# First attention: the turned probabilities come from a product with a diagonal matrix

## The chip, the cores and the metric

The kernel runs on one core of a Trainium2 chip. The metric is the device time of one execution in microseconds (us). Runs of the kernel before took 1969.67 us in the median of three (1962.75 to 1970.55). A profile of one execution shows every instruction of the engines TensorE (PE, its weight loads PEld), VectorE (DVE), ScalarE (ACT), GpSimd (POOL) and of the queue that issues transfers (SP).

## The reference, cut to what matters

The program computes a block of two layers and then a second block, for 512 tokens of 1024 features, all in float32. The change touches only the neighbourhood attention of the very first layer. 512 tokens stand on a grid of 8 rows and 64 columns; there are 8 heads of 64 features, and 256 context tokens:

```python
def neighbourhood_attention(q, k, v, k_ctx, v_ctx, rpb):
    ...
    s_win = jnp.einsum('bhrqd,bhrjkd->bhrqjk', qg, kb).astype(jnp.float32) * scale + bias.astype(jnp.float32)
    s_win = jnp.where(col_mask[:, None, :], s_win, -jnp.inf)
    s_ctx = jnp.einsum('bhrqd,blhd->bhrql', qg, k_ctx).astype(jnp.float32) * scale
    p = jax.nn.softmax(jnp.concatenate([s_win, s_ctx], axis=-1), axis=-1)
    p_win = p[..., :wr * GRID_W].reshape(B, H, rows, GRID_W, wr, GRID_W).astype(v.dtype)
    p_ctx = p[..., wr * GRID_W:].astype(v.dtype)
    o = jnp.einsum('bhrqjk,bhrjkd->bhrqd', p_win, vb) + jnp.einsum('bhrql,blhd->bhrqd', p_ctx, v_ctx)
```

Each query row of the softmax is divided by its own sum; then the rows are multiplied by the values.

## The kernel before, in words

Most of the program is products of 512 tokens with blocks of weights, each done in three passes over high and low parts (lines 1116 to 1118). ScalarE rounds a block of weights to its high part (line 557), GpSimd subtracts to get the low part (line 1011), TensorE multiplies.

The first attention lies between the Fourier branch (line 1390) and the output projection. It runs over 16 items, `PAIRS`: 4 pairs of heads (`hp`) times 4 windows of 16 columns (`w`). The 16 columns times 8 rows of an item are its 128 queries and fill the partitions; its keys are 256 of the window and 256 of the context. Index `e` is the head of the pair. Every step of an item is done for both heads:

- `scores(i)`, TensorE, lines 1414 and 1417: two products for each head, 128 queries by 256 keys, into one bank per head.
- GpSimd, line 1065: the bias of the window plus the mask, into `tm`.
- `row_max(i)`, VectorE, line 1889: score plus bias into `sc`, and the row's extreme into `stat`.
- `exp(i)`, ScalarE, line 696: the exponential in place in `sc`, and the row's sum into `stat`.
- `normalise(i)`, VectorE, lines 1894 and 1898: the reciprocal of both sums (128x2), then one multiplication of 128x512 for each head, in place in `sc`, by the row's reciprocal. Each counts up `p_norm` by one.
- `turn(i)`, TensorE, line 1428: for each head four tiles of 128x128 of `sc` are transposed into bank 6 or 7. The tile of `sc` is loaded as the stationary operand, and the identity (`con`) moves. Head `e` waits for its own `p_norm` and for the copy out of its bank by ScalarE for item i-1.
- `copy_pt(i)`, ScalarE, line 704: the two banks to `pT`.
- `values(i)`, TensorE, line 1442: 8 products of `pT` with the values, 64 outputs wide, into bank 2 or 3.
- after each fourth item, `o_high` (ScalarE, line 710) and `o_low` (VectorE, line 1905) take the bank out into high and low parts.

Each engine has its own order, written out by hand, and semaphores between them. TensorE runs, in step i, `scores(i)`, `values(i-3)`, `turn(i-2)`:

```python
            for i in range(len(PAIRS) + 3):
                if i < len(PAIRS):
                    scores(i)
                if i >= 3:
                    values(i - 3)
                if 2 <= i < len(PAIRS) + 2:
                    turn(i - 2)
```

VectorE runs `row_max(i)`, `normalise(i-1)` in step i, ScalarE runs `copy_pt(i-2)`, `exp(i)`. `sc` has three places, `pT`, `tm` and `stat` two. Before `row_max(i)` VectorE waits until the turn of item i-3 has read its place in `sc`. SP issues two loads of modulation weights behind the last row maximum (line 476); no other transfer hangs on these steps.

Of the kernel before, what the change touches and what calls it, by code (L numbers as in the profile page):

```python
# [14 lines left out]
F32 = mybir.dt.float32  # L15
F32R = mybir.dt.float32r
ALU = mybir.AluOpType
# [3 lines left out]
P = 128  # L21
# [8 lines left out]
KB = 1024  # L30
# [39 lines left out]
def build_program(nc, t):  # L70
    es = ExitStack()
    with es:
        def sem(name):
            return es.enter_context(nc.semaphore(name))
# [3 lines left out]
        def at(name, shape, dt, offset):  # L78
            return nc.alloc_sbuf_tensor_at(name, shape, dt, offset=base + offset)
# [12 lines left out]
        A = o  # L92
# [10 lines left out]
        stat = at("stat", [P, 20, 2], F32, o); o += 160  # L103
# [25 lines left out]
        sc = at("sc", [P, 3, 2, S], F32, A + 68 * KB)  # L129
        pT = at("pT", [P, 2, 2, S], F32, A + 80 * KB)  # L130
        sq = at("sq", [P, 2, S], F32, A + 80 * KB)
        tt = at("tt", [P, 2, S], F32, A + 84 * KB)
        ysb = at("ysb", [P, 2, 4, P], F32, A + 80 * KB)
        cw = at("cw", [P, FG, 2 * P], F32, A + 84 * KB)

# [61 lines left out]
        bank = [nc.alloc_psum_tensor(f"bank{i}", [P, S], F32) for i in range(8)]  # L197
# [28 lines left out]
        tm_zero, tm_ready, s_full, smax, p_exp, p_recip, p_norm = (  # L226
            sem("tm_zero"), sem("tm_ready"), sem("s_full"), sem("smax"),
            sem("p_exp"), sem("p_recip"), sem("p_norm"))
        pt_full, pt_copied, o_full, o_hi, o_lo = sem("pt_full"), sem("pt_copied"), sem("o_full"), sem("o_hi"), sem("o_lo")
# [29 lines left out]
        ident = con[:, C_ID:C_ID + P]  # L259
# [853 lines left out]
        def _(pe):  # L1113
            def passes(out, ah_, al_, bh, bl, first, last):

                pe.matmul(out, ah_, bh, start=first, stop=False)  # L1116
                pe.matmul(out, ah_, bl, start=False, stop=False)  # L1117
                return pe.matmul(out, al_, bh, start=False, stop=last)  # L1118
# [220 lines left out]
            for b in range(2):  # L1339
                for a in range(2):  # L1340
                    tok = slice(P * a, P * a + P)
                    for k in range(KC):
                        last = passes(bank[4 + b][:, BC * a:BC * a + BC], uch[:, k, tok], ucl[:, k, tok], wh[:, b % 2, k, :], wl[:, b % 2, k, :], k == 0, k == KC - 1)
                last.then_inc(ctx_full, 1)
            for b in range(2, 8):
                if b < 4:
                    pe.wait_ge(ctx_free, b - 1)
                    for half in range(2):
                        w = slice(P * half, P * half + P)
                        for k in range(KC):  # L1350
                            if not half and k % 2 == 0:
                                pe.wait_ge(split_lo, lows(b, k // 2 + 1))
                            last = passes(bank[2 + b][:, L * half:L * half + L], wh[:, b % 2, k, w], wl[:, b % 2, k, w], uch[:, k, :], ucl[:, k, :], k == 0, k == KC - 1)
# [5 lines left out]
            for g in range(FG):  # L1359
                for a in range(2):  # L1360
                    last = pe.matmul(bank[4 + g // 2][:, 2 * P * (g % 2) + P * a:2 * P * (g % 2) + P * a + P], cs[:, P * a:P * a + P], w4[:, g, :], start=True, stop=True)
# [58 lines left out]
            def turn(i):  # L1420
                if i == 0:
                    pe.wait_ge(y_ready, FG)
                for e in range(2):
                    pe.wait_ge(p_norm, 2 * i + e + 1)
                    if i:
                        pe.wait_ge(pt_copied, 2 * (i - 1) + e + 1)
                    for c in range(4):
                        last = pe.transpose(bank[6 + e][:, P * c:P * c + P], sc[:, i % 3, e, P * c:P * c + P], ident)
                    last.then_inc(pt_full, 1)

            def values(i):
# [13 lines left out]
# [7 lines that stand above are left out]
# [286 lines left out]
        def _(dve):  # L1738
# [153 lines left out]
            def normalise(i):  # L1892
                dve.wait_ge(p_exp, 2 * i + 2)
                dve.reciprocal(stat[:, 9 + 10 * (i % 2), :], stat[:, 7 + 10 * (i % 2), :]).then_inc(p_recip, 1)
                dve.wait_ge(p_recip, i + 1)
                for e in range(2):
                    x = sc[:, i % 3, e, :]
                    dve.tensor_scalar(x, x, stat[:, 9 + 10 * (i % 2), e:e + 1], None, ALU.mult).then_inc(p_norm, 1)

            def o_low(hp):  # L1900
                dve.wait_ge(o_hi, hp + 1)
# [6 lines left out]
            for i in range(len(PAIRS) + 1):  # L1908
                if i < len(PAIRS):
                    row_max(i)  # L1910
                if i >= 1:
                    normalise(i - 1)
                if i >= 8 and i % 4 == 0:
                    o_low(i // 4 - 2)
# [499 lines left out]
```

## Time and profile before

| | |
|---|---|
| median of 3 runs (lowest, highest) | 1969.67 us (1962.75, 1970.55) |
| the profiled execution | 1971.28 us, its span 1969.5 us |
| TensorE busy | 1932.1 us, 98% of the span |
| VectorE busy | 967.1 us, 49% |
| ScalarE busy | 685.3 us, 35% |
| GpSimd busy | 944.7 us, 48% |
| granted TensorE clock, mean | 0.993 of full |

Times in the trace count from the start of the span. A row of the timeline merges neighbouring instructions of one line: start, length from the first start to the last end, engine, line, operation, output and inputs, the shape, and how many. The ends of matmuls are modelled. For a product the first name behind the arrow is the moving operand and the second the stationary one. What stands in brackets is the engine's idle time before the row and what ended it.

### The profile page before, as it was taken

To read this page: it belongs to the slowest core of one execution; us is meant where nothing else is said; L and a number is where in the kernel's file an instruction comes from. 1 tells how busy PE (TensorE), PEld (TensorE's weight loads), DVE (VectorE), ACT (ScalarE), POOL (GpSimd) and SP (SyncE) were. 2 spreads that over 40 slices of the span, in tenths; PEclk is the share of its full clock that TensorE was granted. 3 is DMA by queue.
4 is the path that set the end of the run, shared out by engine and by line. 5 is a ranking of instruction groups with operands and counts; after the bars stand their busy time and mean duration, and the time that the engine had idled before them with its cause. 6 is when DMAs were issued, how large, how long until landed. Compare 5 with 4: busy or idle time off the path is not lost. (4 is left out here: it accounts for less than half of the span.)

```text
span 1969.5 us, 25202 instructions
## 1 busy us (share of the span) xinstructions
PE 1932.1 (98%) x9932; PEld 1587.5 (81%) x9932; DVE 967.1 (49%) x1515; ACT 685.3 (35%) x907; POOL 944.7 (48%) x699
## 2 busy tenths in 40 slices
PE   7998999999999999999999999999999999999998
PEld 6875787888888888888888667888888888888886
DVE  4666849783755762232333562467654462222132
ACT  4232733121223432221233554456554342122222
POOL 3334365665656454545474213434444464545454
PEclk9999999999999999999999999999999999999999
DMA  8553133744542322222313012221212222232211
GB/s 328 189 171 136 44 150 130 276 171 149 192 153 82 147 86 99 93 107 85 107 64 135 24 42 102 86 85 66 86 65 86 107 86 107 86 107 86 107 64 43
DMA packets 42786, 223.11 MB, mean 113 GB/s; under 512 B 12737, under 2 KB 13249, under 8 KB 17345
## 3 DMA queue, kind: packets, MB, share of 16 engines
q1 hardware_dynamic: 42688, 221.77, 30.8%
q8 instruction: 67, 1.10, 0.2%
q14 instruction: 31, 0.25, 0.0%
HBM read 217.55 MB, written 2.10 MB: 112 GB/s over the span
## 5 line engine op out<-in xcount | busy, mean ns | idle before, releaser
L1011 POOL TENSOR_TENSOR wl<-raw,wh 128x512 fp32r<-128x512 f32 x611 | 862.3, 1442 | 955.1 <-ACT wh L557 842.1
L1116 PE MATMUL bank<-uh,wh 128*128 128x512 f32 x1416 | 564.6, 399 | 2.6 <-POOL wl L1011 2.2
L1118 PE MATMUL bank<-uh,wl 128*128 128x512 f32 x1416 | 552.7, 390 | 0.0
L1117 PE MATMUL bank<-ul,wh 128*128 128x512 f32 x1416 | 552.5, 390 | 0.0
L557 ACT ACTIVATE wh<-raw 128x2048 fp32r<-128x2048 f32 (+1 forms) x148 | 279.4, 1888 | 571.4 <-PE bank L1118 562.3
L1116 PE MATMUL bank<-ah,wh 128*128 128x512 f32 x848 | 331.2, 391 | 1.1 <-DVE al L1973 1.1
L1117 PE MATMUL bank<-al,wh 128*128 128x512 f32 x848 | 330.4, 390 | 0.0
L1118 PE MATMUL bank<-ah,wl 128*128 128x512 f32 x848 | 330.2, 389 | 0.0
L1116 PEld LDWEIGHTS bank<-uh,wh 128*128 128x128 f32 x1416 | 266.1, 188 | 69.0 <-issue 10.2
L1117 PEld LDWEIGHTS bank<-ul,wh 128*128 128x128 f32 x1416 | 266.3, 188 | 56.5 <-issue 3.6
L1118 PEld LDWEIGHTS bank<-uh,wl 128*128 128x128 f32 x1416 | 266.2, 188 | 56.2
L1116 PEld LDWEIGHTS bank<-ah,wh 128*128 128x128 f32 x848 | 159.3, 188 | 35.2 <-DVE al L1973 1.5
L1118 PEld LDWEIGHTS bank<-ah,wl 128*128 128x128 f32 x848 | 159.4, 188 | 33.4
L1117 PEld LDWEIGHTS bank<-al,wh 128*128 128x128 f32 x848 | 159.4, 188 | 32.6
L1924 DVE SCALAR_TENSOR_TENSOR h<-bank,modc,h 128x512 f32<-128x512 f32 x72 | 53.2, 750 | 241.2 <-PE bank L1118 241.2
L1820 DVE CUSTOM_DVE_ANT_0 mraw<-mraw,csilb 128x1024 f32<-128x1024 f32 x72 | 118.4, 1680 | 3.0 <-DMA mraw<-in_w_modr 2.9
L747 ACT ACTIVATE r<-bank 128x512 f32<-128x512 f32 x60 | 35.9, 599 | 225.8 <-PE bank L1118 208.4
L1969 DVE TENSOR_TENSOR v<-r 128x512 f32<-128x512 f32 x64 | 52.3, 817 | 102.4 <-ACT r L747 102.2
L1922 DVE TENSOR_TENSOR h<-bank,h 128x512 f32<-128x512 f32 x32 | 22.1, 692 | 129.5 <-PE bank L1118 129.5
L1973 DVE TENSOR_TENSOR al<-v,ah 128x512 fp32r<-128x512 f32 x64 | 57.0, 891 | 2.2
L2262 DVE TENSOR_TENSOR gz<-bank,gs 128x512 f32<-128x512 f32 x20 | 13.8, 692 | 86.1 <-ACT gs L985 86.1
L1116 PE MATMUL bank<-wh,uh 128*128 128x256 f32 (+1 forms) x192 | 54.8, 285 | 0.0
(285 smaller groups left out, 2117.5 us busy)
## 6 DMA issues: line engine op xcount, KB each, us to landing
raw<-in_w SPq DMA_DIRECT2D x64, 1024.0 KB, 4.8
mraw<-in_w_modr SPq DMA_DIRECT2D x36, 1024.0 KB, 4.8
raw<-in_w_gu SPq DMA_DIRECT2D x22, 1024.0 KB, 4.8
raw<-in_w_hg SPq DMA_DIRECT2D x16, 1024.0 KB, 4.8
raw<-in_w_in SPq DMA_DIRECT2D x8, 1024.0 KB, 9.5
modf<-in_w_modf SPq DMA_DIRECT2D x8, 1024.0 KB, 20.5
raw<-in_w_out SPq DMA_DIRECT2D x8, 1024.0 KB, 5.0
raw<-in_w_dn SPq DMA_DIRECT2D x8, 1024.0 KB, 4.8
```

Source lines behind the costliest of these rows:

```text
L557: act.activation(wh[:, slot, c:c + nk], raw[:, s, 0:nk], ACT.Copy).then_inc(split_hi, 4)
L747: act.activation(r1[:, m % 2], bank[bi][:], ACT.Relu).then_inc(bank_free[bi], 1)
L1011: pool.tensor_tensor(wl[:, slot, c + k:c + k + 2], raw[:, b % RAW, k:k + 2], f32(wh[:, slot, c + k:c + k + 2]), ALU.subtract).then_inc(spl ...
L1116: pe.matmul(out, ah_, bh, start=first, stop=False)
L1117: pe.matmul(out, ah_, bl, start=False, stop=False)
L1118: return pe.matmul(out, al_, bh, start=False, stop=last)
L1820: dve.tensor_tensor_reduce(part[:, a], part[:, a], csilb[:], 1.0, 0.0, ALU.mult, ALU.add, col[:, a:a + 1]).then_inc(mdot_done, 1)
L1922: ins = dve.tensor_tensor(h[:, m, :], bank[bi][:], h[:, m, :], ALU.add)
L1924: ins = dve.scalar_tensor_tensor(h[:, m, :], bank[bi][:], gate, h[:, m, :], ALU.mult, ALU.add)
L1969: dve.tensor_tensor(v1[:, m % 2], r1[:, m % 2], r1[:, m % 2], ALU.mult).then_inc(square_ready, 1)
L1973: dve.tensor_tensor(al[:, m], v1[:, m % 2], f32(ah[:, m]), ALU.subtract).then_inc(a_lo, 1)
L2262: dve.tensor_tensor(gz[:, half], tt[:, half] if n == 0 else bank[bi][:], gs[:, half], ALU.mult).then_inc(gz_ready, 1)
```

## The change

A new tile `diag` holds, for two items in turn and for both heads, a matrix of 128x128. VectorE no longer scales `sc`. It multiplies the identity by the reciprocal sums, both broadcast, in one operation of 128x2x128, and so writes two diagonal matrices. The turn is an ordinary product of the unscaled tile of `sc` (stationary) with the diagonal (moving): output row k, column q is the exponential of query q and key k times the reciprocal sum of q. VectorE waits before it writes `diag` for item i until the turn of item i-2 is done. `p_norm` goes up by two at once. `diag` lies at an offset of 28 KB, in a part of what `fT` held in the Fourier branch.

```diff
+        diag = at("diag", [P, 2, 2, P], F32, A + 28 * KB)
...
                     for c in range(4):
-                        last = pe.transpose(bank[6 + e][:, P * c:P * c + P], sc[:, i % 3, e, P * c:P * c + P], ident)
+                        last = pe.matmul(bank[6 + e][:, P * c:P * c + P], sc[:, i % 3, e, P * c:P * c + P], diag[:, i % 2, e, :], start=True, stop=True)
                     last.then_inc(pt_full, 1)
...
                 dve.wait_ge(p_recip, i + 1)
-                for e in range(2):
-                    x = sc[:, i % 3, e, :]
-                    dve.tensor_scalar(x, x, stat[:, 9 + 10 * (i % 2), e:e + 1], None, ALU.mult).then_inc(p_norm, 1)
+                if i >= 2:
+                    dve.wait_ge(pt_full, 2 * (i - 1))
+                share = stat[:, 9 + 10 * (i % 2), :].rearrange("p (a n) -> p a n", n=1).to_broadcast([P, 2, P])
+                dve.tensor_tensor(diag[:, i % 2], ident.rearrange("p (a n) -> p a n", a=1).to_broadcast([P, 2, P]), share, ALU.mult).then_inc(p_norm, 2)
```

## Rows read from the trace of the kernel before

**Rows 1.** The page's busy times: engine, us, share, instructions.
```profile
PE 1932.1 (98%) x9932; PEld 1587.5 (81%) x9932; DVE 967.1 (49%) x1515; ACT 685.3 (35%) x907; POOL 944.7 (48%) x699
```
**Rows 2.** By window: length, busy PE, PEld, DVE, ACT, POOL, clock, DMA share, GB/s.
```profile
213.03:240.00 26.97, 26.07 (x266) 20.08 (x264) 24.70 (x69) 22.11 (x55) 9.79 (x14) 1.00 0.03 5
```
**Rows 3.** Timeline of all engines, one item.
```profile
209.92 1.09 PE L1428 MATMUL bank<-con,sc 128*128 128x128 f32 x8
210.44 1.46 DVE L1898 TENSOR_SCALAR sc<-sc,stat 128x512 f32<-128x512 f32 x2
210.68 1.09 ACT L704 ACTIVATE pT<-bank 128x512 f32<-128x512 f32 x2 [0.63 <-PE bank L1428]
210.94 0.30 PEld L1414 LDWEIGHTS bank<-kT,qT 64*128 64x128 f32 x4 [0.17 <-issue]
210.94 0.70 PE L1414 MATMUL bank<-kT,qT 64*128 64x256 f32 x4
...
212.01 0.42 PEld L1442 LDWEIGHTS bank<-pT,vwin 128*64 128x64 f32 x8 [0.33 <-ACT pT L704]
212.01 0.66 PE L1442 MATMUL bank<-pT,vwin 128*64 128x128 f32 x8
212.13 0.69 DVE L1889 CUSTOM_DVE_ANT_0 sc<-bank,tm 128x512 f32<-128x512 f32 x1 [0.23 <-PE bank L1417]
...
213.03 1.09 PE L1428 MATMUL bank<-con,sc 128*128 128x128 f32 x8
```
**Rows 4.** Timeline: turns of items 8, 9 and 13, and item 8's copies.
```profile
222.37 1.09 PE L1428 MATMUL bank<-con,sc 128*128 128x128 f32 x8
...
223.41 1.08 ACT L704 ACTIVATE pT<-bank 128x512 f32<-128x512 f32 x2 [0.91 <-PE bank L1428]
...
225.66 1.10 PE L1428 MATMUL bank<-con,sc 128*128 128x128 f32 x8
...
238.11 1.09 PE L1428 MATMUL bank<-con,sc 128*128 128x128 f32 x8
```
**Rows 5.** Lines 1428, 1361 (durations min/median/max); timeline of 1361, 1647, 1378.
```profile
L1428 PE MATMUL bank<-con,sc x128: 272/273/331, 197.1 to 244.8; 128*128 128x128 f32 x128
...
L1361 PE MATMUL bank<-w,cs x16: 269/275/276, 164.6 to 166.3; 128*128 128x128 f32 x16
...
164.63 1.95 PE L1361 MATMUL bank<-w,cs 128*128 128x128 f32 x16
...
168.66 1.16 PE L1378 MATMUL bank<-cw,ff 128*128 128x128 f32 x8
...
1265.46 1.05 PE L1647 MATMUL bank<-ex 128*128 128x128 f32 x8
```
**Rows 6.** Timeline of the last items and the first product behind.
```profile
241.03 1.09 PE L1428 MATMUL bank<-con,sc 128*128 128x128 f32 x8
...
241.78 1.09 ACT L704 ACTIVATE pT<-bank 128x512 f32<-128x512 f32 x2
...
242.92 0.66 PE L1442 MATMUL bank<-pT,vwin 128*64 128x128 f32 x8 [0.80 <-ACT pT L704]
...
243.94 1.09 PE L1428 MATMUL bank<-con,sc 128*128 128x128 f32 x8
...
246.86 0.50 PE L1116 MATMUL bank<-uh,wh 128*128 128x512 f32 x1
```
**Rows 7.** Timeline of item 0: its turn, and the scores behind.
```profile
197.12 0.63 PE L1428 MATMUL bank<-con,sc 128*128 128x128 f32 x4 [0.82 <-DVE sc L1898]
...
198.49 0.70 PE L1414 MATMUL bank<-kT,qT 64*128 64x256 f32 x4
```
**Rows 8.** Groups of VectorE: busy us, mean ns, idle before.
```profile
L2181 DVE TENSOR_TENSOR ex<-cum 128x512 f32<-128x512 f32 x8 | 14.1, 1759 | 0.0
...
L2144 DVE TENSOR_TENSOR qb<-hq,ex 128x512 f32<-128x512 f32 x8 | 5.5, 685 | 0.0
...
L1905 DVE TENSOR_TENSOR ul<-bank,uh 128x128 fp32r<-128x128 f32 x16 | 3.5, 280 | 4.3 <-ACT uh L710 4.3
```

## The prediction

> **What bounds the kernel now.** I read the busy table first. TensorE is busy for 98% of the span [rows 1], so a microsecond added to its stream is a microsecond of the whole unless it falls into one of TensorE's few holes. So the next question is whether the first attention is such a hole. The sums by window say no for the part where all three products alternate: in 26.97 us TensorE is busy 26.07 us, VectorE 24.70, ScalarE 22.11, GpSimd 9.79, at a granted clock of 1.00 (2.4 GHz) [rows 2]. The 0.9 us missing is one gap at the window's end, of the kind that the last items have, 0.80 us ahead of their values, when no scores are left to fill it [rows 6]. VectorE at 92% is close behind, which tempts one to call it the bound; the timeline of one item decides that.
>
> One item (a pair of heads and a window of 16 columns) takes TensorE from 209.92 to 213.03, 3.11 us, in three phases: turn 1.02 us (209.92 to 210.94), scores 1.07 (to 212.01), values 1.02 (to 213.03) [rows 3]. No MATMUL row there has an idle entry; only the weight loads show one, 0.17 and 0.33 us, each beside running products. VectorE's scaling pair ends at 211.90, 1.1 us before the next turn needs it, and VectorE then waits 0.23 us for TensorE's scores. So VectorE follows TensorE and not the reverse. ScalarE starts to copy the turned tile 0.76 us after the turn begins (209.92 to 210.68), after an idle time of 0.63 us that TensorE ends, and is through at 211.77; the values start at 212.01. That is a second loop with only 0.24 us of slack. The turns of items 4 and 13 start at 209.92 and 238.11, 9 periods in 28.19 us: 3.11 each, but for one of 3.29 (222.37 to 225.66) [rows 3, 4].
>
> **The change part by part.** *The turn on TensorE, the main term.* Now a turn is 8 instructions, 128 in all for 16 items of 2 x 4 tiles [rows 5]. An ordinary product of two f32 operands stands in this trace as two instructions for each one in the code: the 8 products of line 1361 are 16 rows, while the 128 calls of transpose are 128 rows. So 128 rows become 256 (and 128 weight loads become 256). Price of one row, start to start, from groups that ran back to back: line 1361, (1.95 - 0.275) / 15 = 0.112 us; line 1647, (1.05 - 0.275) / 7 = 0.111; the turn today, (1.09 - 0.273) / 7 = 0.117 [rows 3, 5]. The two kinds of row cost nearly the same, so a turn goes from 8 x 0.117 = 0.94 to 16 x 0.111 = 1.78 us: +0.84. Eight rows more at the product's own 0.111 would be +0.89. I take 0.86. The upper bound is the slowest group of such rows, line 1378, (1.16 - 0.275) / 7 = 0.126, or 16 x 0.126 - 0.94 = +1.08. The lower bound is 0, if the product were issued as one row; no f32 product with a full tile in the trace is.
>
> Does anything hide this? The PE stream of an item would be 3.11 + 0.86 = 3.97 us, with no idle in it to take it up. The ScalarE loop is stretched too: a half of the turn ends at 7 x 0.111 + 0.275 = 1.05 us instead of 0.62, so copy one starts at 1.17 (with the 0.12 us or so seen today), copy two at 15 x 0.111 + 0.275 + 0.15 = 2.09, and it ends at 2.69. TensorE reaches the values at 1.88 + 1.07 = 2.95, so the slack remains 0.26 us, and TensorE stays the bound.
>
> *Items 1 to 12, with scores beside the turn:* 12 x 0.86 = 10.3 us. *Items 13 to 15, without scores:* here the period is 2.91 us (241.03 to 243.94), and the chain is turn, copies, values: the copies start at 241.78, end at 242.87, and the values start at 242.92 after 0.80 us of idle TensorE [rows 6]. In the new kernel the second copy ends at 2.69, the values start at 2.74 instead of 1.89: +0.85, three times, 2.6 us. That this idle time hides nothing is because the copies hang on the turn's own end; scores that once filled it are gone. *Item 0:* its turn starts at 197.12, held for 0.82 us by VectorE's scaling, and reaches the scores at 198.49, 1.37 us later, because its second half waited for the second scaling [rows 7]. Both halves are released together now, so it takes about 1.88 and adds 0.5 us if it starts as it does today.
>
> *VectorE.* Away go 32 scalings; in come 16 multiplications of 128x256 with two SBUF operands. The pair takes 1.46 us today beside GpSimd. No row shows this operation with this shape; the nearest are a multiply of two SBUF tiles of 128x512, 685 ns, and 128x128 at 280 ns from a bank, which puts 256 columns near 0.42 us. An upper bound is the slowest 128x512 with a broadcast operand, 1759 ns [rows 8]. VectorE's work per item is 24.70 x 3.11 / 26.97 = 2.85 us now [rows 2]; less 1.46 and with 0.42 that makes 1.81 us, at most 3.15, against 3.97 of TensorE: hidden either way. If it were not hidden each 0.1 us over would cost 1.6 us. What VectorE can give back is small. The one long period began with copies that start 1.04 us behind their turn instead of 0.76 (223.41 for the turn of 222.37) [rows 4]; I see no cause for it in VectorE's rows and count on it neither coming nor going (0.2 us). At item 0 a turn released earlier by VectorE would be worth up to 0.5 us, which I leave out because GpSimd runs beside it there and can hold up an operation on SBUF.
>
> *The new wait* (VectorE on the turn of item i-2 before it writes the diagonal of item i) stands behind the maxima of item i+1, and these wait for scores that TensorE issues after that turn. So it is always met when it is reached: 0. Nothing is queued behind it that would be late. The diagonal's place holds nothing else that is live then. No DMA is added or moved.
>
> *After the stage* TensorE goes straight into the output projection (246.86, [rows 6]); weights for it are already split, and ScalarE, GpSimd and VectorE take up their work there relative to the stage's end. I find nothing there that would absorb a later start.
>
> Sum: 0.5 + 10.3 + 2.6 = 13.4 us. The profiled execution took 1971.28 us (span 1969.5), which gives 1984.7. The median of the runs shown is 1969.67, 1.6 below that execution, so 1983 in terms of the median.
>
> One rule of the Trainium skill speaks for a worse result. The page "TensorE: Matmul & The Clock Gate", section Terms, states that the transpose mode of the loads and products on trn2 is four times faster for FP32. Here a transposed tile takes one row of 0.117 us and a product's two rows 0.22 us, a factor of 1.9, not 4. By that rule the turn would be 4 x 0.94 = 3.74 us, +2.8 each; the sum by it would be about +44 us. What supports the rows against it is that they are full 128x128 tiles with 128 moving columns at the same clock.
>
> **The rivals.**
> (a) *The product costs four times a transposed tile.* Operands from this place (a tile just written by ScalarE, a diagonal just written by VectorE) might run slower than lines 1361 and 1647. The place is the turn, the price 2.8 us per item from the first item, 15.6 times: 2014 us. Against it: line 1647 reads tiles just written by VectorE and costs 0.111. For it: no row. The rule above gives this number.
> (b) *Part of the growth hides in the weight loads' idle time.* They idle 0.17 + 0.33 us per item [rows 3]. If the extra loads ran there and the products closed up, 0.5 x 12 = 6 us come off: 1977, within the uncertainty. Against: the MATMUL rows have no idle time at all.
> (c) *VectorE is the bound, not slower than before.* Mechanism: 24.70 of 26.97 us busy, the scaling held up beside GpSimd; take 1.04 us (1.46 - 0.42) from its item and the period falls until ScalarE bounds it at 22.11 / 26.97 x 3.11 = 2.55 us, 12 x 0.56 = 6.7 us off: 1963. This needs the turn to cost no more than today, one row per product. It decides only below that point, since at two rows TensorE's stream alone is 3.97. VectorE's wait for TensorE in each item speaks against it. If one row is issued and VectorE is no bound, the result is 1969.
> (d) *The copies become the bound.* The long period shows what that looks like: a copy 0.28 us late cost 0.18. Should every new turn's last copy come 0.28 us later than I have it, the price is 12 x 0.18 = 2.2 us, so 1985.
>
> **How the numbers follow.** Main case 0.79 (with (d) inside its range), (b) 0.08, (c) with the one-row form 0.05, (a) 0.05, the rest 0.03 for price surprises in between. A difference under 0.5% (9.8 us) can't be told from none here; the three runs themselves span 7.8 us. The main case's own range is 1979 (lower price, runs that fall low) to 1989 (0.126 us per row: 15 x 1.08 + 0.6 = 16.8, and 2 more). For 8 in 10, with (b) partly in, 1976 to 1991. Slower by over 0.5% (above 1979.5): 0.84; within: 0.13, mostly (b) and (c); faster: 0.03.
>
> **What would show it.** In the changed profile: 256 rows of TensorE at the turn's line where 128 were, 16 in about 1.95 us (first start to last end); a period of 3.97 us; no idle entry before the products of items 1 to 12; the copies of one item no longer a pair back to back but 0.9 us apart; VectorE near 1.8 us busy for each item with idle time ended by TensorE; the output projection starting 13 us later, and the same distance from there to the end. I am wrong if the rows are 128, if the period is not TensorE's sum of phases, or if the distance behind the stage changes by more than 2 us.

## The result and the profile after

| | before | after |
|---|---|---|
| first set, 6 runs each, median (lowest, highest) | 1967.76 us (1962.75, 1970.55) | 1979.78 us (1977.68, 1982.90) |
| ratio, 95% interval | | 1.0061 (1.0050 to 1.0073) |
| second set, on one chip, 23 and 6 runs | 1969.54 us (1963.13, 1974.38) | 1980.80 us (1977.60, 1982.45) |
| ratio, 95% interval | | 1.0063 (1.0049 to 1.0077) |
| profiled execution, its span | 1971.28, 1969.5 us | 1980.05, 1978.2 us |
| first turn to output projection | 49.74 us | 64.17 us |

The change costs 12 us, 0.6%. The stage that it touches, from the start of the first turn to the first product of the output projection, grew by 14.43 us; why the total shows less is taken up below.

Where [rows 1] had 9932 products of TensorE the page after has 10060, 128 more; all of them are at the turn's line, which has 256 rows where it had 128. The sums by window of items 4 to 11 (length, busy PE, PEld, DVE, ACT, POOL, clock, DMA share, GB/s) answer to [rows 2]:

```profile
PE 1941.7 (98%) x10060; PEld 1599.2 (81%) x10060; DVE 961.3 (49%) x1499; ACT 686.9 (35%) x907; POOL 945.5 (48%) x699
...
211.03:243.59 32.56, 32.56 (x322) 27.23 (x320) 20.67 (x57) 21.69 (x51) 11.20 (x16) 1.00 0.01 2
```

TensorE is busy for all of the 32.56 us of eight items, 4.07 each. VectorE fell from 92% of the window to 63%, 2.58 us an item (20.67 / 8), and ScalarE from 82% to 67%. One item, in the timeline of all engines, to be laid beside [rows 3]:

```profile
206.97 2.05 PE L1429 MATMUL bank<-diag,sc 128*128 128x128 f32 x16
...
207.54 1.00 DVE L1900 TENSOR_TENSOR diag<-con,stat 128x256 f32<-128x256 f32 x1
208.22 0.60 ACT L705 ACTIVATE pT<-bank 128x512 f32<-128x512 f32 x1 [1.24 <-PE bank L1429]
...
208.95 0.70 PE L1415 MATMUL bank<-kT,qT 64*128 64x256 f32 x4
209.05 0.60 ACT L705 ACTIVATE pT<-bank 128x512 f32<-128x512 f32 x1 [0.24 <-PE bank L1429]
...
210.01 0.42 PEld L1443 LDWEIGHTS bank<-pT,vwin 128*64 128x64 f32 x8 [0.33 <-ACT pT L705]
210.01 0.66 PE L1443 MATMUL bank<-pT,vwin 128*64 128x128 f32 x8
210.13 0.69 DVE L1890 CUSTOM_DVE_ANT_0 sc<-bank,tm 128x512 f32<-128x512 f32 x1 [1.59 <-PE bank L1418]
...
211.03 2.05 PE L1429 MATMUL bank<-diag,sc 128*128 128x128 f32 x16
```

The turn takes 1.98 us instead of 1.02 (206.97 to 208.95); scores (1.06) and values (1.02) are as they were. The copies are two rows now, 0.83 us apart, and ScalarE waits for TensorE ahead of each. VectorE waits 1.59 us for the scores here, where it waited 0.23. The first item and the last ones (timeline of TensorE, to [rows 6, 7]):

```profile
194.78 2.02 PE L1429 MATMUL bank<-diag,sc 128*128 128x128 f32 x16 [0.81 <-DVE diag L1900]
196.74 0.70 PE L1415 MATMUL bank<-kT,qT 64*128 64x256 f32 x4
...
251.43 2.05 PE L1429 MATMUL bank<-diag,sc 128*128 128x128 f32 x16
254.17 0.66 PE L1443 MATMUL bank<-pT,vwin 128*64 128x128 f32 x8 [0.69 <-ACT pT L705]
255.19 2.05 PE L1429 MATMUL bank<-diag,sc 128*128 128x128 f32 x16
...
258.95 0.50 PE L1117 MATMUL bank<-uh,wh 128*128 128x512 f32 x1
```

Item 0 takes 1.96 us up to the scores instead of 1.37; a late item 3.76 instead of 2.91. The growth adds up: 0.59 + 12 x 0.96 - 0.18 + 3 x 0.85 = 14.5, the 14.43 measured. The 0.18 is the one period of 3.29 in [rows 4], which has no counterpart. What began it is still there: item 8's turn starts at 227.31, and its copies (timeline of ScalarE) come 1.54 us behind it, together, where other items have 1.25.

```profile
228.85 1.15 ACT L705 ACTIVATE pT<-bank 128x512 f32<-128x512 f32 x2 [1.51 <-PE bank L1429]
```

They end at 230.00, before TensorE is through with the longer turn and the scores (3.04 us behind the turn's start, 230.35), so the lateness is hidden now. Why item 8's copies are late in both kernels stays open.

### The profile page after: what moved, and what is told of

It is laid out like the page before. It is cut to its first block and busy times, and to the rows that moved or that the text cites. A ratio compares the mean times of both kernels' runs of the same rounds, so it can differ in the third digit from the quotient of the medians.

```text
span 1978.2 us, 25458 instructions
## 1 busy us (share of the span) xinstructions
PE 1941.7 (98%) x10060; PEld 1599.2 (81%) x10060; DVE 961.3 (49%) x1499; ACT 686.9 (35%) x907; POOL 945.5 (48%) x699
## 3 DMA queue, kind: packets, MB, share of 16 engines
q8 instruction: 68, 1.11, 0.2%
## 5 line engine op out<-in xcount | busy, mean ns | idle before, releaser
L2264 DVE TENSOR_TENSOR gz<-bank,gs 128x512 f32<-128x512 f32 x20 | 13.8, 692 | 86.1 <-ACT gs L986 86.1
```

## The experiments

The first four are compared with the same 23 runs of the kernel before, the others with 13 more, median 1968.22 us.

**The changed kernel again.** No edit.

> The changed kernel once more, to size the whole against the stage. Theory T (TensorE is the bound and pays for the rows): turns of 16 rows, periods of 4.07 us, the stage from the first turn to the output projection 64.2 us against 49.7, and a total 14.4 us above the kernel before when the half-clock stretches outside the stage are equal on both sides; the six runs so far gave 12.0. Rival R (part of the growth is given back behind the stage): the distance from the output projection to the end is again about 3.4 us shorter than before even with equal clock stretches, and the total stays at 11 to 12 us.

1980.80 us, ratio 1.0063 (1.0049 to 1.0077). The stage took 64.16 us (turn at 196.97, output projection at 261.13). Call what lies between the first product of the output projection and the end of the span the distance. It is 1719.3 us here, as in the first profile of this kernel, and 1722.6 in the kernel before: shorter by 3.4 us. But the granted clock is not equal. The sums by window of the kernel before show where it is below full:

```profile
1080.00:1100.00 20.00, 18.95 (x122) 14.96 (x120) 7.69 (x31) 7.02 (x17) 4.99 (x4) 0.91 0.29 106
1180.00:1200.00 20.00, 18.38 (x113) 13.64 (x112) 8.66 (x27) 11.03 (x23) 5.78 (x6) 0.91 0.21 68
1955.00:1969.00 14.00, 6.87 (x49) 5.59 (x47) 7.00 (x10) 1.00 (x2) 0.00 (x0) 0.77 0.40 150
```

and those of the changed kernel (its first profile), where two of the three are absent and the last nearly so, with one elsewhere:

```profile
340.00:350.00 10.00, 8.86 (x32) 7.17 (x33) 9.83 (x12) 2.99 (x3) 6.89 (x5) 0.83 0.53 205
1080.00:1100.00 20.00, 19.78 (x137) 18.08 (x135) 0.11 (x1) 3.28 (x4) 5.46 (x5) 1.00 0.29 106
1180.00:1200.00 20.00, 18.49 (x124) 12.62 (x122) 13.58 (x51) 11.98 (x36) 4.97 (x4) 1.00 0.00 1
1965.00:1978.00 13.00, 5.07 (x48) 3.82 (x46) 7.00 (x10) 1.00 (x2) 0.00 (x0) 0.97 0.43 161
```

A loss of 0.09 over 20 us is 1.8 us of full clock. The kernel before has two such stretches and one of 0.23 x 14 = 3.2 us, about half of it behind TensorE's last product; the changed kernel has one of 0.17 x 10 = 1.7, at 340, where VectorE is busy for 9.83 of 10 us. Two of the experiments below have other stretches (first diag_only, then product_only):

```profile
1080.00:1100.00 20.00, 18.95 (x121) 15.02 (x121) 7.53 (x30) 6.87 (x16) 5.00 (x4) 0.91 0.29 106
1180.00:1200.00 20.00, 18.29 (x118) 13.54 (x117) 8.82 (x29) 11.15 (x24) 6.55 (x6) 1.00 0.22 68
1950.00:1967.00 17.00, 9.29 (x66) 7.34 (x64) 7.69 (x11) 2.30 (x5) 2.58 (x2) 0.98 0.33 123
...
1095.00:1115.00 20.00, 18.95 (x121) 15.46 (x121) 6.56 (x28) 6.53 (x15) 5.32 (x5) 0.91 0.30 105
1195.00:1220.00 25.00, 23.38 (x139) 17.78 (x140) 9.91 (x30) 12.28 (x27) 8.16 (x7) 0.93 0.26 83
```

With only the stretch near 1100 the distance is 1720.5 (diag_only), with those near 1100 and 1200 it is 1721.75 (product_only), with the last one too 1722.6 (the kernel before). So the first two cost about 1.2 us each and the last 0.9, against the 1719.3 of the changed kernel. Other profiles test this. The kernels one_row and tail_copies have a stretch between 320 and 340, the one near 1190 and the last one: 1719.3 + 1.2 + 0.9 = 1721.4, and both measure 1721.4. A third, transpose_twice, has only the one near 1100 and measures 1720.4, as diag_only does, though its stage is 13 us longer. And product_only has the changed kernel's stage of 64.16 us with a distance that is 2.5 us longer, so it is not the longer stage that shortens the distance. I find nothing of the growth given back by the work behind the stage. Rival R falls, although its numbers came (3.4 us shorter again, a total up by 11.3): they came without the equal clock that it supposed. Theory T's 14.4 for the total is not seen directly either.

The mean granted clock of each timed run is known as well. The 12 runs of the changed kernel in both sets have 0.9961 on the average, the 23 of the kernel before 0.9948. Where the clock is the same the two kernels stand 13.9 us apart at 0.995 (3 runs before, 2 after), 13.8 at 0.996 (1 and 3), 14.0 at 0.997 (5 and 3) and 14.7 at 0.998 (2 and 2), though 11.8 at 0.994 (6 and 2). One straight slope of time on clock through all 35 runs puts the difference at equal clock at 13.6 us (95% interval 12.9 to 14.2). So a better clock in the changed kernel's runs covers most of what the total lacks; some 0.8 us to the stage's 14.4 is left without an account.

**The product alone.**

```diff
-    last = pe.transpose(bank[6 + e][...], sc[:, i % 3, e, P * c:P * c + P], ident)
+    last = pe.matmul(bank[6 + e][...], sc[:, i % 3, e, P * c:P * c + P], ident, start=True, stop=True)
```

> The kernel before, with the eight transposes of a turn replaced by ordinary products with the identity; VectorE scales as before. Theory T: the whole loss sits here: 256 rows, turn phase 1.98 us instead of 1.02, period 4.07, total as the changed kernel's within 1.5 us. Rival V (VectorE's part of the change costs or gives something): it stands several us from the changed kernel, lower if the diagonal costs, higher if freeing VectorE was worth something.

1982.26 us, ratio 1.0066 (1.0051 to 1.0081). Timeline of TensorE:

```profile
198.99 2.02 PE L1428 MATMUL bank<-con,sc 128*128 128x128 f32 x16 [0.83 <-DVE sc L1898]
...
211.17 2.05 PE L1428 MATMUL bank<-con,sc 128*128 128x128 f32 x16
213.15 0.70 PE L1414 MATMUL bank<-kT,qT 64*128 64x256 f32 x4
215.24 2.05 PE L1428 MATMUL bank<-con,sc 128*128 128x128 f32 x16
...
263.15 0.50 PE L1116 MATMUL bank<-uh,wh 128*128 128x512 f32 x1
```

The same turn of 1.98 us, the same period of 4.07, and a stage of 64.16 us with the scaling still on VectorE. The total is 1.5 us above the changed kernel's, just inside what I expected; at equal clock, by the slope above, it is 13.3 us over the kernel before against the changed kernel's 13.6. The whole loss is this one call.

**VectorE's part alone.** The changed kernel with the call of `pe.transpose` by `ident` put back.

> The changed kernel with the transposes by the identity kept: VectorE builds the diagonals and no longer scales, and the diagonals are not used, so the probabilities go unnormalised into the values. Theory T: period 3.11 as before, total within 1 us of the kernel before (the one long period of 3.29 and item 0 may give 0.2 to 0.5). Rival (c), VectorE was the bound: the period falls to about 2.55 and the total by 6.7 us.

1968.13 us, ratio 1.0001 (0.9990 to 1.0013). TensorE's turns:

```profile
213.16 1.09 PE L1429 MATMUL bank<-con,sc 128*128 128x128 f32 x8
...
216.28 1.09 PE L1429 MATMUL bank<-con,sc 128*128 128x128 f32 x8
...
222.50 1.09 PE L1429 MATMUL bank<-con,sc 128*128 128x128 f32 x8
...
225.79 1.09 PE L1429 MATMUL bank<-con,sc 128*128 128x128 f32 x8
```

3.11 as before, and the one long period of 3.29 is there as well, so it was not VectorE's scaling. The stage took 49.35 us (197.63 to 246.98), 0.4 less, all of it at item 0. Rival (c) falls: an engine at 92% was not the bound. It was close to being it, closer than the 92% says, which is the mean of a window whose end has less work for VectorE. In the kernel before VectorE's row maxima start like this:

```profile
203.34 0.68 DVE L1889 CUSTOM_DVE_ANT_0 sc<-bank,tm 128x512 f32<-128x512 f32 x1
...
206.13 0.68 DVE L1889 CUSTOM_DVE_ANT_0 sc<-bank,tm 128x512 f32<-128x512 f32 x1
```

No idle time stands between them: a round takes VectorE 2.79 us, and every fourth item adds about 0.8 for the subtractions of line 1905. That is 2.99 us an item on the average against TensorE's 3.11. Only in the rounds in which VectorE has caught up does it wait for TensorE, as in [rows 3].

**One row for each product.**

```diff
-    diag = at("diag", [P, 2, 2, P], F32, A + 28 * KB)
+    diag = at("diag", [P, 2, 2, P], F32R, A + 28 * KB)
+    scr = at("scr", [P, 3, 2, S], F32R, A + 68 * KB)
...
-    act.activation(x, x, ACT.Exp, ...)
+    act.activation(scr[:, i % 3, e, :], x, ACT.Exp, ...)
...
-    last = pe.matmul(bank[6 + e][...], sc[...], diag[:, i % 2, e, :], start=True, stop=True)
+    last = pe.matmul(bank[6 + e][...], scr[...], diag[:, i % 2, e, :], start=True, stop=True)
```

> The changed kernel with the exponentials and the diagonals written as fp32r, so that the turn's product has operands of that type. Theory T (the price is one row for each product of a full tile): 128 rows again, start to start 0.112 us as all rows of 128 columns show, turn phase about 1.07 us, period 3.15 to 3.2, total 0 to 1.5 us above the kernel before. Rival S (a product is dearer than a transposed tile whatever the number of rows): the period stays near 4.07 and the total 12 to 14 us up. Rival (c): below 3.11.

1968.79 us, ratio 0.9995 (0.9981 to 1.0009): as fast as the kernel before, 12 us faster than the changed one.

```profile
207.34 1.11 PE L1430 MATMUL bank<-diag,scr 128*128 128x128 f32 x8
...
210.47 1.11 PE L1430 MATMUL bank<-diag,scr 128*128 128x128 f32 x8
```

The operands are written as fp32r here, so this is a test of the price and not the same arithmetic. The period is 3.13 us, a little below what I expected: a row costs (1.11 - 0.275) / 7 = 0.119 from start to start by the way of [rows 5], against 0.117 for a transposed tile. The stage is 51.12 us, 1.4 longer than before, of which 1.2 lie at item 0, where the granted clock was down to 0.50 (198 to 200 us). That the product is dear here because it is issued twice is shown, together with the next experiment.

**Transposed twice.**

```diff
+    pe.transpose(bank[6 + e][...], sc[:, i % 3, e, P * c:P * c + P], ident)
     last = pe.transpose(bank[6 + e][...], sc[:, i % 3, e, P * c:P * c + P], ident)
```

> The kernel before, with every tile transposed twice into the same place: 16 rows a turn, all of the cheap kind. It tells the number of rows from the kind of row. If the number is the price (theory T): 8 more rows at the 0.109 us from start to start that transposes show, period 3.11 + 0.87 = 3.98 us, stage (first turn to output projection) about 13 us longer than before. If what costs is that they are products with their slower weight loads (rival K): period far below 3.98, near 3.11.

1981.99 us, ratio 1.0073 (1.0056 to 1.0090). The scores (timeline of TensorE) follow at the period:

```profile
206.17 0.70 PE L1414 MATMUL bank<-kT,qT 64*128 64x256 f32 x4
...
210.16 0.70 PE L1414 MATMUL bank<-kT,qT 64*128 64x256 f32 x4
```

3.99 us, and the stage 62.83 us (196.33 to 259.16), 13.1 longer than before. Eight extra rows of the cheap kind cost 0.87 of the 0.96 us that the change costs. Rival K falls; the kind of row is worth the other 0.09.

**Diagonals built three and seven times.** VectorE's multiplication runs two or six times more, each behind the one before:

```diff
+    for r in range(2):        # 6 in the second kernel
+        dve.tensor_tensor(diag[:, i % 2], ...).then_inc(p_pre, 1)
+        dve.wait_ge(p_pre, 2 * i + r + 1)
     dve.tensor_tensor(diag[:, i % 2], ...).then_inc(p_norm, 2)
```

> The changed kernel with VectorE building each pair of diagonals three times over, one behind the other: VectorE gets about 1 us more work per item (2 x 0.43 and a wait each), 2.6 to 3.5 us of 4.07. Theory T: it has the room, the period stays 4.07 and the total within 1 us of the changed kernel. Rival V (VectorE or its turn behind GpSimd is already part of the 4.07): the period grows by 0.3 us or more, the total by 4 us or more.

> The same with seven builds: VectorE would need 2.6 + 6 x 0.48 = 5.5 us per item, more than TensorE's 4.07. If the reading of VectorE's slack (1.5 us per item) is right, the period becomes VectorE's, about 5.5 us, and TensorE shows idle time ended by VectorE's diagonal or row maximum in every item. If the period stays near 4.07 the busy times of VectorE do not mean what I take them to mean.

Three builds: the turns stand at 211.16, 215.23, 219.30, a period of 4.07 with no idle entry, as expected. But the total is 1985.01 us, ratio 1.0088 (1.0072 to 1.0105), some 4 us above the changed kernel; that part of the expectation was wrong. TensorE idles 2.22 us for the first diagonals where it idled 0.81, which makes 1.4 us ahead of the stage. The stage is 67.03 us (196.12 to 263.15), 2.9 longer, and all of it lies between the turns of items 0 and 1, in windows where the granted clock is 0.50 and 0.72: 2.0 and 1.1 us of full clock lost. Together that is the 4 us.

```profile
196.12 3.75 PE L1430 MATMUL bank<-diag,sc 128*128 128x128 f32 x16 [2.22 <-DVE diag L1904]
...
196.00:200.00 4.00, 3.88 (x18) 3.69 (x20) 2.95 (x8) 0.69 (x2) 1.65 (x2) 0.50 0.01 2
200.00:204.00 4.00, 4.00 (x32) 3.01 (x33) 2.00 (x7) 1.91 (x5) 1.29 (x2) 0.72 0.02 4
```

Seven builds (one run, 2001.49 us), turns of items 3 and 4:

```profile
215.06 2.05 PE L1430 MATMUL bank<-diag,sc 128*128 128x128 f32 x16 [0.85 <-DVE diag L1904]
220.05 2.05 PE L1430 MATMUL bank<-diag,sc 128*128 128x128 f32 x16 [0.85 <-DVE diag L1904]
```

Here VectorE is the bound: a period of 4.99 us (5.79 in the two where its subtractions of line 1911 fall), and idle time of TensorE that VectorE ends. It is less than the 5.5 expected: the seven builds took 3.58 us and not 1.00 + 6 x 0.48 = 3.88, and the 2.6 held a share of the subtractions that most items do not have. This is what a VectorE bound looks like; neither kernel of the change shows it.

**Copies of the late items shared.** The kernel before, with VectorE taking the second copy of items 13 to 15.

```diff
+    def copy_second(i):
+        dve.wait_ge(o_full, i - 1)
+        dve.wait_ge(pt_full, 2 * i + 2)
+        dve.tensor_copy(pT[:, i % 2, 1, :], bank[7][:]).then_inc(pt_copied, 1)
```

> The kernel before, with VectorE taking the second of the two copies out of the banks for items 13 to 15, where TensorE idles 0.80 us each. Theory T (there the chain is turn, copies, values): each of the three periods loses about 0.4 us, 2.91 to 2.5, the stage 1.2 us, too little for the total to tell (0.06%). Rival: the copies on two engines do not overlap or VectorE comes late, and the periods stay at 2.91.

1967.92 us, ratio 0.9999 (0.9989 to 1.0010), and the stage 50.30 us, 0.6 longer than before: my expectation was wrong.

```profile
238.85 1.09 PE L1428 MATMUL bank<-con,sc 128*128 128x128 f32 x8
...
240.35 0.68 DVE L1911 COPY pT<-bank 128x512 f32<-128x512 f32 x1
241.09 0.66 PE L1442 MATMUL bank<-pT,vwin 128*64 128x128 f32 x8 [1.15 <-DVE pT L1911]
...
242.12 1.09 PE L1428 MATMUL bank<-con,sc 128*128 128x128 f32 x8
```

In item 14, shown here, VectorE reaches the copy only after the scaling and the subtractions that stand ahead of it, and takes 0.68 us for it. The values wait 1.15 us, not 0.80, and the period is 3.27; the other two are 3.08 and 2.97. The last one shows that there was nothing to gain: VectorE was idle, yet its copy began 1.20 us behind the turn's start (243.32 for 242.12), when the second half of the turn was done, about when ScalarE's second copy begins.

## Why the prediction was right

- **The bound.** Right. TensorE's stream, phase after phase, set the period before and after; freeing VectorE gave 0.4 us (diag_only), and building the diagonals three times left the period alone. The argument was weaker than it read. VectorE does not wait for TensorE "in each item": of the 13 pairs of row maxima that start between 200 and 238 us only four show such a wait, and VectorE's margin was 0.12 us an item. Also the 0.9 us missing in [rows 2] are not one gap: 0.80 are the gap of item 13, and 0.10 fall in the long period.
- **The number of rows.** Right, 256, and shown to be the price: one row instead of two takes the loss away.
- **The turn, +0.86 us an item.** The mechanism was right, the size was off: +0.96. The term that was mis-sized is the difference of the two prices, 0.117 and 0.111, each taken as (length - last row) / (rows - 1). The turn starts with a slow row (331 ns at most in line 1428, [rows 5]), and over 8 rows this raises the mean; the groups of lines 1361 and 1647 have none (276 ns at most). A transposed tile further on costs 0.109 (0.87 / 8, transposed twice), the product's row 0.112, so the sum should have been 8 x 0.112 for the added rows, 8 x 0.003 for the others, and a slower first row. That one is seen in the timeline cut short behind a turn's start, in the changed kernel and in the kernel before:

```profile
206.97 0.38 PE L1429 MATMUL bank<-diag,sc 128*128 128x128 f32 x1
```

```profile
209.92 0.33 PE L1428 MATMUL bank<-con,sc 128*128 128x128 f32 x1
```

The first row is 0.05 us longer, and 0.90 + 0.02 + 0.05 = 0.97 against the 0.96 measured. The alternative that I had beside it, 8 x 0.111 = 0.89, was nearer.
- **No cover.** Right; rival (b) falls, no MATMUL row has an idle entry in items 1 to 12, as before. The weight loads' 0.33 us is still there.
- **ScalarE's copies.** Expected at 1.17 and 2.09 us behind the turn's start, measured 1.25 and 2.08; the values start at 3.04 instead of 2.95, with the longer turn. Rival (d) did not occur: the one late copy, item 8's, cost nothing.
- **Late items.** Values at 2.74 us, measured 2.74; +0.85 three times, right. **Item 0** +0.59 for +0.5.
- **VectorE.** The multiplication was put at 0.42 us. That holds where GpSimd is silent, in the last items; beside GpSimd it is 1.00 (its line over the run, min/median/max, and one late item):

```profile
L1900 DVE TENSOR_TENSOR diag<-con,stat x16: 426/997/1001, 194.2 to 252.0; 128x256 f32<-128x256 f32 x16
...
244.17 0.43 DVE L1900 TENSOR_TENSOR diag<-con,stat 128x256 f32<-128x256 f32 x1
```

So VectorE has 2.58 us an item and not 1.81; it stayed below the bound of 3.15 and hidden. Of the 0.77 between them 0.58 is this operation; the rest is the 2.85 for the kernel before, which was read from a window with less than its full work (2.99 by the rounds above). The Trainium skill, page "SBUF — State Buffer", section "SBUF: two separate sides", says that an operation of VectorE with two SBUF inputs and one of GpSimd that reads SBUF exclude each other for a whole instruction. The trace agrees in that the operation took 0.57 us longer beside GpSimd's; it does not show which instruction waited for which.
- **Rival (a), four times the price.** Falls: 16 x 0.112 against 8 x 0.109 us is 2.05 times, and nearly all of that is the number of rows. The Trainium skill, page "TensorE: Matmul & The Clock Gate", section Terms, gives the transpose mode as four times faster for FP32. That is not what this trace shows at 128 moving columns; the measurement decides.
- **The total.** 1983 forecast, 1979.8 measured; the term sum of 13.4 lies between the measured 12.0 (11.3 in the second set) and the stage's 14.4. In the two profiles the gap between stage and total (14.4 and 8.7 us of span) is the clock outside the stage: 3.4 us behind it as shown above, 2.3 ahead of it (the first turn starts at 197.12 and at 194.78; from 16 to 32 us the granted clock was 0.79 before and 1.00 after). The fastest timed runs stand 14.9 us apart (1962.75 and 1977.60 of 29 and 12). Both intervals, up to 1.0073 and 1.0077, reach 14.4 or more. At equal clock the timed runs stand 13.6 us apart (12.9 to 14.2). So the 13.4 is a good forecast of that, but the nearness of 1983 to 1979.8 is in part luck: the sum was 1.0 us short of the stage, and the clock, for which it had no term, took about 2 us off the total. Whether the kernel before really draws more half-clock stretches, or this is chance, stays open.
- **The sign of being wrong.** One of those named did appear: the distance behind the stage changed by 3.4 us, more than 2. It was meant to catch work that absorbs the later start. By the profiles above it was the clock instead; the sign should have been tied to equal clock. The other two did not appear: the rows are 256, and the period is the sum of TensorE's phases.

## What to carry to other kernels

Count the rows that an instruction becomes before weighing engines against each other: an f32 product of full tiles is two rows where a transposed tile is one, and moving a scaling into it took the turn from 1.02 to 1.98 us to free an engine that was not the bound. An engine that is 92% busy and waits for another again and again is not the bound, but only the length of its rounds without a wait (2.79 us, 2.99 with the subtractions, against 3.11) tells how near it is. When two totals are compared at a few tenths of a per cent, compare the granted clock of the runs too. Price a row by a long group or by the difference of two groups, since a short group hides its start in the mean.

## What the runs showed of the hardware

At 128 moving columns the price from start to start hardly depends on the kind: 0.109 us transposed, 0.112 for each half of an f32 product, and 8 rows of fp32r in 1.11 us where 8 transposed ones take 1.09. VectorE's 128x256 multiplication of two SBUF operands took 0.43 us alone and 1.00 beside GpSimd. A stretch of lower clock (a granted clock of 0.91 over 20 us; at 1090 to 1092 us it was 0.50, the level of 1.2 GHz) cost about 1.2 us of the end time where TensorE was the busy engine. With three builds the clock fell to 0.50 behind an idle time of TensorE of 2.22 us; but one_row had 0.50 at the same place (198 to 200 us) behind 0.83 us, and the kernel before had full clock behind 0.82, so the idle time is not shown to be the cause.
